# A decoder layer on eight cores: the first convolution input projected from the scaled input with the shift as a bias, and modulation loads and fillers moved later

**Profiler page.** The page is one execution under the profiler, slowest core; times in us unless marked ns, Lnnn a source line. Parts: engine busy times, 40 slices in busy tenths (PEclk is TensorE's granted clock), DMA queues, the critical chain, the costliest instruction groups (busy, mean ns, idle before and its releaser), DMA issues.

```text
span 830.3 us, 12685 instructions; the slowest of 8 cores (826.0 to 830.3 us)
## 1 busy us (share of the span) xinstructions
PE 767.1 (92%) x4232; PEld 380.1 (46%) x4232; DVE 438.6 (53%) x745; ACT 222.9 (27%) x392; POOL 275.3 (33%) x302
## 2 busy tenths in 40 slices
PE   0098989999999999999999999999999999999993
PEld 0033445544554555545544444444444444444661
DVE  0137354675787765475489833212124422278866
ACT  1111353436334465514431100111110011122321
POOL 2012244755655543111044300121210024344755
PEclk9999998999999999999999999999999999999997
DMA  8999989550202552355366500242421026434212
GB/s 149 197 177 217 175 243 197 122 137 5 76 21 77 137 119 77 82 120 124 57 144 154 134 1 0 77 99 54 99 55 25 1 77 151 78 77 127 93 74 113
DMA packets 19934, 85.96 MB, mean 104 GB/s; under 512 B 2464, under 2 KB 2720, under 8 KB 17056
## 3 DMA queue, kind: packets, MB, share of 16 engines
q0 software_dynamic: 8496, 43.52, 29.9%
q1 hardware_dynamic: 11376, 41.64, 14.7%
HBM read 116.08 MB, written 8.39 MB: 150 GB/s over the span
## 4 chain that ended last, share of the span: by engine, by line
PE 82%; DMA 9%; issue 3%; DVE 2%; POOL 2%; ACT 1%; DVEq 0%; POOLq 0%; ACTq 0%
PE ps L624 37%; PE ps L651 18%; PE ps L382 8%; PE ps L438 6%; PE ps L373 6%; DMA arena<-ada_w_l 6%; DMA arena<-x_l 4%; PE ps L390 2%; PE ps L445 2%; PE ps L507 1%; PE ps L481 1%; POOL arena L1238 1%; PE ps L547 0%; PE ps L549 0%; PE ps L533 0%
## 5 line engine op out<-in xcount | busy, mean ns | idle before, releaser
L624 PE MATMUL ps<-arena 128*128 128x512 bf16 (+1 forms) x1520 | 308.7, 363 | 0.0
L624 PEld LDWEIGHTS ps<-arena 128*128 128x128 bf16 x1520 | 148.6, 98 | 155.7 <-issue 1.7
L651 PE MATMUL ps<-arena 128*128 128x512 bf16 x704 | 154.6, 379 | 0.9 <-DVE arena L1066 0.9
L1066 DVE TENSOR_TENSOR arena<-ps,arena 128x512 bf16<-128x512 f32 (+1 forms) x95 | 61.8, 651 | 165.0 <-PE ps L624 149.8
L813 ACT ACTIVATE arena<-ps 128x512 f32<-128x512 f32 (+1 forms) x95 | 53.3, 564 | 308.3 <-PE ps L624 308.2
L651 PEld LDWEIGHTS ps<-arena 128*128 128x128 bf16 x704 | 68.8, 98 | 82.7 <-issue 1.2
L382 PE MATMUL ps<-arena 128*128 128x512 bf16 x384 | 86.8, 379 | 0.1
L373 PE MATMUL ps<-arena 128*128 128x512 bf16 x352 | 83.5, 386 | 3.2 <-ACT arena L705 2.3
L1328 POOL TENSOR_TENSOR arena<-arena 128x1024 bf16<-128x1024 f32 x22 | 52.5, 2388 | 102.1 <-PE ps L651 101.6
L1264 POOL DMA_DIRECT2D arena<-w_gu_l x37 | 21.6, 586 | 170.3 <-PE ps L624 165.0
L1112 DVE TENSOR_TENSOR arena<-ps,arena 128x512 f32<-128x512 f32 x62 | 42.2, 689 | 36.1 <-PE ps L651 35.9
(11 more groups left out here) (92 smaller groups left out, 737.4 us busy)
## 6 DMA issues: line engine op xcount, KB each, us to landing
arena<-w_gu_l POOLq DMA_DIRECT2D x37, 512.0 KB, 5.4
arena<-ada_w_l POOLq DMA_DIRECT2D x12, 1024.0 KB, 11.7
arena<-w_down SPq DMA_DIRECT2D x22, 512.0 KB, 3.7
arena<-x SPq DMA_DIRECT2D x16, 512.0 KB, 3.7
out<-arena SPq DMA_DIRECT2D x15, 512.0 KB, 2.7
arena<-w_in_l POOLq DMA_DIRECT2D x6, 1024.0 KB, 46.9
arena<-x_l POOLq DMA_DIRECT2D x2, 2048.0 KB, 26.2
arena<-x_l SPq DMA_DIRECT2D x2, 2048.0 KB, 17.0
```

Of the source, the lines that this page charges most:

```text
L624: ins = e.matmul(ps[pb + gu][:, 0:ncol], lhsT=wgu[w][:, gu, kc, :], rhs=h2T[b][:, kc, cs], start=(kc == 0), stop=(kc == 7))
L651: ins = e.matmul(ps[pb + half], lhsT=aT[:, tb, fi, t * 128:(t + 1) * 128], rhs=wd_s[:, fi, half * 512:(half + 1) * 512], start=(fi == 0), ...
L1066: e.tensor_tensor(out=aT[:, b, fi, cs], in0=ps[2 * (k % 2) + 1][:, 0:ncol], in1=sgate[k % 4][:, 0:ncol], op=ALU.mult).then_inc(s["dve_a"], 1)
```

**Starting point.**

- median of three runs: 830.68 us (830.34 to 884.51)
- the profiled execution: 831.83 us, span of its slowest core 830.3 us
- spans of the eight cores: 826.0 to 830.3 us, granted TensorE clock 0.99
- TensorE busy: 767.1 us (92%)
- VectorE / ScalarE / GpSimd busy: 438.6 / 222.9 / 275.3 us
- TensorE's waits for modulation weights (L364): 38.9 us in 5 waits

**Task.**

```python
sc = jax.nn.silu(c)
mod = sc @ ada_w + ada_b                       # 1024 -> 6 * 1024
shift_m, scale_m, gate_m, shift_f, scale_f, gate_f = split(mod, 6)
h = x * (1.0 + scale_m) + shift_m
z = h @ w_in                                   # 1024 -> 3584: cg, xin, bg (512 each), q, k, v, g (512 each)
y_conv = bg * conv3(cg * xin)                  # causal, 3 taps
y_ret  = silu(g) * groupnorm(retention(rotary(q), rotary(k), v))    # chunks of 128 tokens
x = layernorm(alpha * x + gate_m * (concat(y_conv, y_ret) @ w_out))
h = x * (1.0 + scale_f) + shift_f
x = layernorm(alpha * x + gate_f * ((silu(h @ w_gate) * (h @ w_up)) @ w_down))
```

**Patch.**

1. GpSimd's queue loads piece 0 of `w_in` ahead of the two shift pieces, and in one transfer and not in two halves. 
2. ScalarE and VectorE first write x * (1 + scale) of the first block into the buffer of the second block, and c1 of the first block is projected from it. The shift's share of c1 (shift @ w_in, the shift as two bfloat16 parts) is 64 matmuls of one column each into a column of PSUM, and ScalarE adds it as the bias when it copies c1 out. The full h of the first block is still written, for c2, c3, q, k, v and g.
3. Fillers and loads move: `ada(2)` from step 3 to step 4, `x` of block 2 from steps 2 and 3 to steps 3 and 4, `ada(3)` to `ada(6)` and the convolution inputs of later blocks by up to one step; the loads of the modulation pieces, one bias row and a rotary table follow later. 
4. The first rotary table is issued after piece 1 of `w_in` has landed, not after piece 0's first half.
5. At the end GpSimd takes `affine_x2` of row block 13 ahead of the statistics of block 14, and those of block 15 ahead of `affine_x2` of block 14.

```diff
     F[1] = [[], [], [c[0]], [c[1]] + ada(0) + [c[2]]]
-    for n in (2, 3):
-        c = conv(4 + n)
-        F[n] = [[c[0]] + x(2, 4 * n - 8, 4 * n - 7), ada(n - 1) + x(2, 4 * n - 7, 4 * n - 5), [c[1]] + x(2, 4 * n - 5, 4 * n - 4), [c[2]]]
-    c = conv(8) + conv(9) + conv(10) + conv(11)
-    F[4] = [[c[0]], [], [c[1]] + ada(3), []]
-    F[5] = [[c[2]], [], [c[3]] + ada(4), [c[4]]]
-    F[6] = [[c[5]], [], [c[6]] + ada(5), []]
-    F[7] = [[c[7]], [], [c[8]] + ada(6), [c[9]]]
-    F[8] = [[c[10]] + x(3, 0, 2), x(3, 2, 4), [c[11]] + ada(7), [("c1", 12)]]
-    F[8][2] = [c[11]] + x(3, 4, 8) + ada(7)
+    c = conv(6)
+    F[2] = [[c[0]], ada(1), [c[1]], [c[2]]]
+    c = conv(7)
+    F[3] = [[c[0]] + x(2, 0, 1), x(2, 1, 2), [c[1]] + x(2, 2, 4), [c[2]]]
+    F[4] = [ada(2) + x(2, 4, 6), x(2, 6, 8), [("c1", 8)], []]
+    F[5] = [[("c2", 8)], [], [("c3", 8)] + ada(3), [("c1", 9)]]
+    F[6] = [[("c2", 9)], [], [("c3", 9)] + ada(4), []]
+    F[7] = [[("c1", 10)], [], [("c2", 10)] + ada(5), [("c3", 10)]]
+    F[8] = [[("c1", 11)] + x(3, 0, 2), ada(6) + x(3, 2, 4), [("c2", 11)] + x(3, 4, 8) + ada(7), [("c3", 11), ("c1", 12)]]
...
             e.wait_ge(s["act_sc"], 1)
-            for i in range(4):
+            for i in range(3):
                 e.wait_ge(d_ada[2 + i], 16)
                 mod_columns(adab[i], (4, 4, 5, 6)[i], (0, 4, 0, 0)[i])
-            for half in range(2):
-                e.wait_ge((d_win[0], s["d_win0b"])[half], 16)
-                e.wait_ge(s["act_h"], 2 * half + 2)
-                e.wait_ge(s["dve_h"], 2 * half + 2)
-                for cc in range(4):
-                    for kc in range(4 * half, 4 * half + 4):
-                        ins = e.matmul(ps[cc], lhsT=win[:, 0, kc, cc * 128:(cc + 1) * 128], rhs=hT[0][:, kc, :],
-                                       start=(kc == 0), stop=(kc == 7))
-                    if half == 1:
-                        ins.then_inc(s["pe_c1"], 1)
+            e.wait_ge(d_win[0], 16)
+            e.wait_ge(s["act_hu"], 4)
+            e.wait_ge(s["dve_hu"], 4)
+            for cc in range(4):
+                for kc in range(8):
+                    ins = e.matmul(ps[cc], lhsT=win[:, 0, kc, cc * 128:(cc + 1) * 128], rhs=hT[1][:, kc, :],
+                                   start=(kc == 0), stop=(kc == 7))
+                ins.then_inc(s["pe_c1"], 1)
+            e.wait_ge(d_ada[5], 16)
+            mod_columns(adab[3], 6, 0)
+            e.wait_ge(s["dve_sh"], 2)
+            for cc in range(4):
+                for kc in range(8):
+                    for part in range(2):
+                        ins = e.matmul(ps[7][:, cc:cc + 1], lhsT=win[:, 0, kc, cc * 128:(cc + 1) * 128], rhs=sh2[:, kc, part:part + 1],
+                                       start=(kc == 0 and part == 0), stop=(kc == 7 and part == 1))
+            ins.then_inc(s["pe_b1"], 1)
+            e.wait_ge(s["act_h"], 4)
+            e.wait_ge(s["dve_h"], 4)
+            e.wait_ge(s["dve_b1"], 1)
             e.wait_ge(d_win[1], 16)
             for cc in range(4):
                 proj_conv(1, cc, 4 + cc).then_inc(s["pe_c2"], 1)
...
+            e.wait_ge(s["dve_mod"], 1)
+            e.wait_ge(d_x[0], 16)
+            for dc in range(4):
+                e.activation(out=hT[1][:, dc, :], in_=xblk[:, dc, :], func=AF.Copy, scale=modT[:, 8 + dc:9 + dc]).then_inc(s["act_hu"], 1)
             for dc in (0, 1, 4, 5):
                 e.wait_ge(s["dve_mod"], 2 if dc < 4 else 3)
                 h_mod(0, dc)
+            e.wait_ge(s["dve_b1"], 1)
             for cc in range(4):
                 e.wait_ge(s["pe_c1"], cc + 1)
-                e.activation(out=Cs4[cc], in_=ps[cc], func=AF.Copy).then_inc(s["act_cs"], 1)
+                e.activation(out=Cs4[cc], in_=ps[cc], func=AF.Identity, bias=b1[:, cc:cc + 1], scale=one1[:, 0:1]).then_inc(s["act_cs"], 1)
...
+            e.wait_ge(s["dve_mod"], 1)
+            e.wait_ge(d_x[0], 16)
+            for dc in range(4, 8):
+                e.tensor_scalar(out=hT[1][:, dc, :], in0=xblk[:, dc, :], scalar1=modT[:, 8 + dc:9 + dc], scalar2=None,
+                                op0=ALU.mult).then_inc(s["dve_hu"], 1)
             for half in range(2):
...
                 e.wait_ge(s["dve_mod"], 2 + half)
+                if half == 1:
+                    e.tensor_scalar(out=sh2[:, :, 0], in0=modT[:, 0:8], scalar1=1.0, scalar2=None, op0=ALU.mult).then_inc(s["dve_sh"], 1)
+                    e.wait_ge(s["dve_sh"], 1)
+                    e.tensor_tensor(out=sh2[:, :, 1], in0=modT[:, 0:8], in1=sh2[:, :, 0], op=ALU.subtract).then_inc(s["dve_sh"], 1)
                 h_mod(0, 4 * half + 2)
                 h_mod(0, 4 * half + 3)
+            e.wait_ge(s["pe_b1"], 1)
+            e.tensor_scalar(out=b1, in0=ps[7][:, 0:4], scalar1=1.0, scalar2=None, op0=ALU.mult).then_inc(s["dve_b1"], 1)
...
             x_load(0)
+            win_load(0)
             for i in range(2, 4):
                 ada_load(adab[i], d_ada[2 + i], ADA_FIRST[i])
-            e.dma_start(out=win[:, 0, 0:4, :], in_=win_d[:, 0, 0:4, :]).then_inc(d_win[0], 16)
-            e.dma_start(out=win[:, 0, 4:8, :], in_=win_d[:, 0, 4:8, :]).then_inc(s["d_win0b"], 16)
             for j in range(1, 4):
                 win_load(j)
             e.wait_ge(s["act_h"], 4)
...
-                if n < 7:
-                    e.wait_ge(s["pe_ada"], 4 + n)
-                    ada_load(adal[(n + 1) % 2], d_ada[(n + 1) % 2], ADA_LATER[n + 1])
+                if n in (1, 2, 4, 5, 6, 7):
+                    j = n + 1 if n < 3 else n
+                    e.wait_ge(s["pe_ada"], 4 + j - 1)
+                    ada_load(adal[j % 2], d_ada[j % 2], ADA_LATER[j])
...
                     n = p[2]
-                    if n == NT - 1:
+                    if n == NT - 2:
                         affine_x2(n - 1)
                     rstd_row(n, l2[n % 2], s["dve_mv2"], s["pl_ve2"], s["pl_rstd2"], s["act_x2"])
-                    if 1 <= n < NT - 1:
+                    if 1 <= n and n != NT - 2:
                         affine_x2(n - 1)
...
-            e.wait_ge(d_win[0], 16)
+            e.wait_ge(d_win[1], 16)
             e.dma_start(out=identb, in_=identb_d).then_inc(s["d_idb"], 16)
             e.dma_start(out=rope[0].rearrange("p a b -> p (a b)"), in_=rope_d[0]).then_inc(d_rope[0], 16)
...
             x_load(2)
-            e.dma_start(out=G_f, in_=adabg_d[1:2, :].partition_broadcast(128)[:, 0, :]).then_inc(s["d_gate1"], 16)
-            e.wait_ge(s["dve_rb"], 8)
-            e.dma_start(out=rope[0].rearrange("p a b -> p (a b)"), in_=rope_d[2]).then_inc(d_rope[0], 16)
             for n in range(3, NT):
...
+                if n == 6:
+                    e.dma_start(out=G_f, in_=adabg_d[1:2, :].partition_broadcast(128)[:, 0, :]).then_inc(s["d_gate1"], 16)
+                    e.wait_ge(s["dve_rb"], 8)
+                    e.dma_start(out=rope[0].rearrange("p a b -> p (a b)"), in_=rope_d[2]).then_inc(d_rope[0], 16)
```

More of the change, by code:

```diff
@@ L100, in filler_banks @@
     B = {("c1", 4): 0}
-    B.update({("ada", j): j + 1 for j in range(3)})
+    B.update({("ada", j): j + 1 for j in range(2)})
     B.update({("h2", g): (2, 3, 2, 3, 0, 1, 2, 3)[g] for g in range(8)})
@@ L228, in build @@
     eps1 = A.alloc([1], F32)
+    one1 = A.alloc([1], F32)
     modT = A.alloc([32], F32)
     mod2 = A.alloc([16], F32)
+    sh2 = A.alloc([8, 2], BF16)
+    b1 = A.alloc([4], F32)
     G_m = A.alloc([D], F32)
@@ L304, in build @@
         "d_xt0 d_xt1 d_wgu0 d_wgu1 d_wgu2 d_wgu3 d_wgu4 d_wgu5 d_wgu6 d_out0 d_out1 d_out2 d_out3 d_wd0 d_wd1 "
[1 row of a table removed]
-        "pe_ada pe_qk pe_vg pe_c1 pe_c2 pe_c3 pe_trqk pe_S pe_r pe_T pe_try pe_out pe_h2 pe_gu pe_dn "
-        "act_sc act_h act_v act_sg act_yT act_cs act_qkT act_u16 act_rn act_x1 act_h2 act_si act_x2 "
-        "dve_z dve_mod dve_h dve_ada dve_m2 dve_rb dve_u dve_pm dve_yv dve_yc dve_bn dve_mv dve_u32a "
[1 row of a table added]
+        "pe_ada pe_b1 pe_qk pe_vg pe_c1 pe_c2 pe_c3 pe_trqk pe_S pe_r pe_T pe_try pe_out pe_h2 pe_gu pe_dn "
+        "act_sc act_hu act_h act_v act_sg act_yT act_cs act_qkT act_u16 act_rn act_x1 act_h2 act_si act_x2 "
+        "dve_z dve_mod dve_hu dve_sh dve_b1 dve_h dve_ada dve_m2 dve_rb dve_u dve_pm dve_yv dve_yc dve_bn dve_mv dve_u32a "
         "dve_res dve_bn1 dve_mv1 dve_nmr1 dve_lng dve_lnb dve_a dve_dn dve_bn2 dve_mv2 dve_lng2 dve_last "
@@ L458, in fill @@
                     e.wait_ge(s["dve_rb"], 4)
-                if it in (("ada", 0), ("ada", 1), ("ada", 2)):
+                if it in (("ada", 0), ("ada", 1)):
                     e.wait_ge(s["act_sg"], it[1] + 2)
@@ L592, in _ @@
                         e.wait_ge(s["act_sg"], 4)
-                        e.wait_ge(s["dve_ada"], 3)
+                        e.wait_ge(s["dve_ada"], 2)
                     proj_tok(n, 0, s["pe_qk"])
@@ L859, in _ @@
             e.memset(U32, 0.0)
+            e.memset(one1, 1.0)
             e.memset(zero2, 0.0).then_inc(s["dve_z"], 1)
@@ L871, in h_mod @@
```

(2 more changed lines are left out.)

**Predicted.** Transfers were taken to bound the kernel up to 75 us, TensorE after that. Sum: 830.7 + 0.5 (start) - 4 (deferrals) - 0.5 (end) = 826.7 us, range 823.5 to 830.5.

**Outcome.** The kernel needs nearly the same time, 0.39% more.

The changed kernel takes 833.55 us (median of 7 runs, 833.22 to 834.26) against 830.47 us before: slower, with a ratio of 1.0039 (95% interval 1.0028 to 1.0051), or 3.1 us. The profiled execution took 833.49 us, its slowest core's span is 832.0 us, the others' 829.4 to 831.3 us. In some executions the cores of one die ran at a lower granted clock and took longer (the 884.51 us in the table of the kernel before is one): these are left out of every comparison, and where all executions had it, in the last experiment, only the four cores of the other die are compared.

The account below looks back on a forecast made before the run.

Parts of the forecast that it names:

- the deferrals: Retention step 3: waits of 2.9 us and 2.2 us of slow matmuls go, about 1 us returns; net gain 4 us.
- The end: Last row's statistics no longer behind both GpSimd passes, 1.8 us freed; block 14's store later; 0.5 us of gain counted.
- The start: First block: c1 1.6 us sooner, c2 1.5 us late but covered by a 2.3 us wait; 0.5 us of loss.
- the next wait: Retention step 3, after the removed wait: TensorE then waits for mask and state, about 1 us.
- The size of the wait: Retention step 3: a wait of 2.9 us for a modulation piece is taken away.
- The clock: Step 3: 16 matmuls took 5.77 us against 3.6; these 2.2 us go if TensorE no longer idles that long.
- a way to the other side: TensorE idle and slow around c2, late rotary table, holes in steps 3 to 5: 3 us plus 3 us lost, 833 us.

Follow-up runs that it names:

- the last experiment: The kernel before with modulation piece 2 at the head of step 4 and block 2's h writes put off: mean span 832.8 us against 827.7, over cores 0 to 3.

**Why the prediction was wrong.**

It forecast 826.7 us, 4 us faster; the kernel became 3.1 us slower. Two parts of the change cost time, and the forecast had both as gains: GpSimd's new order at the end (+1.8 us, forecast -0.5) and the deferrals, that is the modulation pieces, h writes and convolution inputs moved to later retention steps (+1.4 us, forecast -4). These numbers are of the mean span over the cores, by which the change costs 3.4 us (830.5 against 827.1). The new order at the end, alone in the kernel before, made it 1.8 us longer, the deferrals on top of it 1.4 us more, and the new start 0.3 us more, which is within the scatter. The end is the largest cost; the deferrals are the largest error of the forecast.

**The start: right.** It was argued that projecting c1 earlier is worth nothing, because the same bytes stand before the second block's x, and 0.5 us of loss was put down. The second projection began 1.2 us later (1.5 us was forecast), and the wait for the second block's h is gone. On the mean of the cores the retention began at 94.6 us in the four profiles with the new start and at 93.9 us in the four others compared, which is near the 0.5 us. With the start as before and all else changed, the mean span was 830.3 us against 830.5 us.

**The end: wrong, and the largest single cost.** The change lets GpSimd take its pass over row block 13 ahead of the statistics of block 14, and the statistics of block 15, the last, ahead of its pass over block 14. The forecast counted 0.5 us of gain: 1.8 us, because the last row's statistics would no longer stand behind two GpSimd passes, less what the later store of block 14 would take back. The step that failed is the 1.8 us: nothing was put down for what the pass of block 13 would run beside in its new place. With the new order alone in the kernel before, the time from TensorE's last matmul to the end grew from 12.1 us to 13.8 or 13.9 us on every core. The traces show how. The two passes of blocks 12 and 13 now run back to back (4.67 us) while VectorE centres block 14, and that instruction takes 2.85 us against 1.30. So VectorE's last addition starts 1.5 us later against the same last matmul, and the last row's statistics come only 0.6 us earlier. Block 14's own pass, now behind them, ends at 826.9 us. Its store is issued ahead of the last two, so these go out at 827.4 us and not at 826.2, though VectorE has the last result 0.5 us earlier than before (826.3 against 826.8 us). With block 13's pass put back, and the rest of the new order kept, the centring took 1.29 us and the stretch 12.2 us. By these traces the loss needs both halves of the new order, the slow centring and block 14's pass behind the last statistics; the first half without the second was not run.

**The deferrals: wrong by 5.4 us.** The forecast took the wait for one modulation piece in retention step 3 (2.9 us) and the slow matmuls behind it (2.2 us) as saved, less 1 us for the next wait: a gain of 4 us, where the deferrals cost 1.4 us. Three steps failed.

- *The size of the wait.* The forecast took both numbers from the slowest core of one execution and counted them whole. In that execution seven of the eight cores waited for the piece, 1.1 to 3.4 us; step 3 took 9.1 us on the core that did not wait, 9.7 us on the one that waited 1.1 us and 11.4 to 14.3 us on the others, 12.5 us on the mean. In the one other trace with the same retention code, that with the end alone changed, the mean was 10.9 us. The retention's own chain stood right behind: with that piece alone moved, TensorE waited 1.19 us there. The forecast's 1 us was right in size, but the wait is for the retention's gated output, not for mask and state. The mean span fell by 1.2 us, not by 4.
- *What the moved work had covered.* The forecast costed the piece and left out the h writes of the next block, which the change defers with it. They end in the middle of step 4, so that the block's first projection can't stand at the step's head. There TensorE has 0.9 us of one-column matmuls while ScalarE copies q and k and normalizes the heads, and waits 0.49 and 1.02 us. With these writes put off as well in the kernel before, step 4 took 17.2 to 17.3 us on the four cores compared, with the same work for which it took 14.5 to 14.6 us with the piece alone moved. The whole cost of the deferrals is not in that step. The steps 3 to 9 hold the same TensorE work in both profiles and took 102.5 us before and 104.3 us after, on the mean of the cores. Step 3 became 2.3 us shorter and the steps 6 and 7 together 2.1 us; step 8, which got 2.5 us of matmuls more, became 4.0 us longer, and step 9, with no more work but the wait for the convolution's output at its head, 1.2 us.
- *The clock.* It was assumed that removing one long wait keeps TensorE fast. In the profile of the changed kernel every core still has 16 slow matmuls, up to 5.30 us against 3.6. On five cores they stand in step 3, behind waits of 0.7 and 1.2 us, and the step's granted clock is 0.84; on three they stand in step 4, behind two more waits of 0.5 and 1.0 us, at 0.89. Each makes its step 1.7 us longer. What decides whether the clock falls is not shown: behind the same waits of 0.7 and 1.2 us it fell on one core of eight with the piece alone moved, and with the start as before and all else changed it fell on three of eight, in step 3, and on none in step 4.

That the convolution inputs pushed to later steps were the cost was tested too: with them back in place the mean span was 830.8 us, no better. The steps 8 and 9 got shorter, and the steps 4, 6 and 7 longer.

The forecast named a way to the other side, 833 us, from 3 us at the start and 3 us in the steps. That this number lies near the measured one is luck: the start cost next to nothing, and the end was not in it.

On the slowest cores of the two profiles TensorE's last matmul ends at 818.2 us in both, so there the whole difference of the spans, 1.7 us, is the end; these are two different cores of two executions, and on the mean of the cores the last matmul ends 0.5 us later in the changed kernel.

Left open: how the 1.4 us of the deferrals divide, since the later loads and the later modulation pieces 3 to 6 were not run alone and the h writes only in executions that are hard to compare; and why the clock falls on some cores behind the same waits.

**What to carry to other kernels.**

Before crediting a removed wait, list what ends next on the same engine and what else the moved filler had covered; of 5 us that stood in one core's trace, 1.2 us were to be had on the mean of eight. Read a wait on every core, not on the slowest one alone. In a serial end, where every engine is nearly free, an instruction moved forward can slow its neighbour on another engine: place it where the neighbour does not run, and follow the store that leaves first in the queue. The price could have been read ahead of the change: on its slowest core the kernel before has three centrings of 2.8 to 2.9 us, each issued during a GpSimd pass, where they cost the end nothing.

**What the runs showed of the hardware.**

VectorE's centring (`scalar_tensor_tensor`, two inputs in SBUF, 128x1024 in float32) and GpSimd's pass (`tensor_tensor`, two inputs in SBUF, the same size) hold each other up, and the one that is issued second waits. In the traces of all runs but the last, on every core, a centring took 1.27 to 1.30 us in 736 cases and 2.55 to 2.91 us in 224. These 224 are exactly the ones issued while a pass was running, and each of them ended 1.08 to 1.09 us after that pass. The other way round, a pass begun during a centring took 3.02 to 3.15 us, and any other 2.33 to 2.37 us. The kernel before shows both on its slowest core:

```profile
743.61 1.28 DVE L1121 SCALAR_TENSOR_TENSOR arena<-arena 128x1024 f32<-128x1024 f32 x1
743.97 3.13 POOL L1332 TENSOR_TENSOR arena<-arena 128x1024 f32<-128x1024 f32 x1
...
749.57 2.34 POOL L1332 TENSOR_TENSOR arena<-arena 128x1024 f32<-128x1024 f32 x1
750.09 2.91 DVE L1121 SCALAR_TENSOR_TENSOR arena<-arena 128x1024 f32<-128x1024 f32 x1
```

In the changed kernel's end the centring of block 14 was issued at 817.9 us, 0.6 us into the second of the two passes, and took 2.85 us: 1.8 us to the end of the pass, and 1.1 us more. The Trainium skill's page "SBUF — State Buffer", section "Who interferes with whom", says that a VectorE instruction with two SBUF inputs contends with a GpSimd instruction that reads SBUF, that the port pair they share is an exclusive lock, and that issue order decides which of them blocks. The traces agree, with the numbers above.
